# Storing and fetching y at the end of the state-space stage: each fetch moved behind the next group's store

**Profiler page.** How to read it: one execution, slowest core, us unless ns; L and a number is a source line. 1 busy time by engine, 2 the same in 40 slices (tenths; PEclk the granted TensorE clock), 3 DMA queues, 4 the chain that set the end, 5 groups by cost and what they waited for, 6 DMA issues and landing times.

```text
span 1309.6 us, 24650 instructions
## 1 busy us (share of the span) xinstructions
PE 1266.8 (97%) x10085; PEld 1230.6 (94%) x10085; DVE 852.3 (65%) x1246; ACT 507.1 (39%) x767; POOL 345.0 (26%) x353
## 2 busy tenths in 40 slices
PE   6999999999999999999999988999999999999997
PEld 5999997789999999999999887999999999999997
DVE  5563336867788588564685596433786785785785
ACT  5311136432453453331342144223543542542553
POOL 0000005625100000899999662212000000000011
PEclk9999999999999999999999999999999999999999
DMA  6232332313323223152223996323223223223212
GB/s 163 61 87 82 85 97 74 85 47 115 94 81 91 86 81 97 49 121 81 79 82 105 174 164 149 95 80 112 65 97 97 70 92 107 80 71 113 80 65 73
DMA packets 214411, 121.98 MB, mean 93 GB/s; under 512 B 34816, under 2 KB 210616, under 8 KB 214336
## 3 DMA queue, kind: packets, MB, share of 16 engines
q1 hardware_dynamic: 213504, 120.74, 34.4%
q10 hardware_dynamic: 832, 0.21, 0.1%
HBM read 110.18 MB, written 10.75 MB: 92 GB/s over the span
## 4 chain that ended last, share of the span: by engine, by line
PE 82%; DVE 6%; DMA 3%; SPq 3%; ACT 2%; issue 2%; POOL 1%; DVEq 0%; ACTq 0%; POOLq 0%
PE ps L405 56%; PE ps L2116 19%; SPq L657 1%; DVE wlo L389 1%; SPq L692 1%; DMA d_y<-U 1%; PE ps L1859 1%; PE ps L2219 1%; DVE x L1661 1%; DMA late<-d_taps 1%; DMA xtok<-in_x_prompt 1%; PE ps L1999 0%; PE ps L2207 0%; DMA Cst<-in_state_mlstm_C 0%; PE ps L1869 0%
## 5 line engine op out<-in xcount | busy, mean ns | idle before, releaser
L405 PE MATMUL ps<-xg_hi,whi 128*128 128x288 f32 x1424 | 304.7, 294 | 1.1 <-DVE wlo L389 0.5
L405 PE MATMUL ps<-xg_hi,wlo 128*128 128x288 f32 x1424 | 304.5, 295 | 0.0
L405 PE MATMUL ps<-xg_lo,whi 128*128 128x288 f32 x1424 | 302.0, 293 | 0.0
L405 PEld LDWEIGHTS ps<-xg_hi,whi 128*128 128x128 f32 x1424 | 227.8, 188 | 2.7 <-issue 1.1
L405 PEld LDWEIGHTS ps<-xg_lo,whi 128*128 128x128 f32 x1424 | 227.4, 187 | 0.0
L405 PEld LDWEIGHTS ps<-xg_hi,wlo 128*128 128x128 f32 x1424 | 226.7, 187 | 0.0
L384 ACT ACTIVATE whi<-raw 128x1024 fp32r<-128x1024 f32 x83 | 87.7, 1058 | 269.9 <-PE ps L405 262.9
L389 DVE TENSOR_TENSOR wlo<-raw,whi 128x1024 fp32r<-128x1024 f32 x83 | 129.4, 1559 | 59.7 <-ACT whi L384 59.4
L405 PE MATMUL ps<-hid_hi,whi 128*128 128x288 f32 x640 | 137.9, 297 | 5.5 <-DVE hid_lo L1808 5.0
L405 PE MATMUL ps<-hid_lo,whi 128*128 128x288 f32 x640 | 137.0, 295 | 0.0
L405 PE MATMUL ps<-hid_hi,wlo 128*128 128x288 f32 x640 | 137.0, 295 | 0.0
(11 more groups left out here) (402 smaller groups left out, 2200.7 us busy)
## 6 DMA issues: line engine op xcount, KB each, us to landing
raw<-in_ffn_w_up SPq DMA_DIRECT2D x64, 512.0 KB, 4.0
raw<-in_ffn_w_down SPq DMA_DIRECT2D x24, 1024.0 KB, 5.0
raw<-in_mlstm_w_in SPq DMA_DIRECT2D x25, 512.0 KB, 3.8
raw<-in_ffn_w_down SPq DMA_DIRECT2D x16, 512.0 KB, 3.7
raw<-in_s_w_glu SPq DMA_DIRECT2D x16, 512.0 KB, 3.8
raw<-in_mlstm_w_out SPq DMA_DIRECT2D x8, 512.0 KB, 3.8
late<-d_taps SPq DMA_DIRECT2D x32, 128.0 KB, 6.5
d_u<-unat SPq DMA_DIRECT2D x64, 36.0 KB
```

Source lines behind the costliest of these rows:

```text
L405: last = nc.tensor.matmul(ps[:, 2 * s + c, 0:HN], w[:, s, k, :], a[:, k, c * HN:(c + 1) * HN], start=(k == 0 and n == 0), stop=(k == KT - ...
```

**Timings so far.**

| what | value |
|---|---|
| median of 3 runs (lowest to highest) | 1313.65 us (1313.62 to 1314.98) |
| profiled execution, its time | 1311.41 us |
| profiled execution, its span | 1309.6 us |
| TensorE matmul busy | 1266.8 us (97%) |
| DVE busy | 852.3 us (65%) |
| ACT busy | 507.1 us (39%) |
| TensorE granted clock, mean | 0.998 |
| chain that ended last: line 692 (issues of the stores of y) | 1% |
| chain that ended last: waits for `d_y<-U` to land | 1% |

**Task.**

```python
h_re = acr * h0r - aci * h0i + bcr
h_im = acr * h0i + aci * h0r + bci
y = (jnp.einsum('gcp,blgp->blgc', c_re.astype(f32), h_re)
     - jnp.einsum('gcp,blgp->blgc', c_im.astype(f32), h_im)
     + d_skip.astype(f32).reshape(S5_GROUPS, S5_GROUP) * u)
y = jax.nn.gelu(y.reshape(B, L, D_MODEL)).astype(x.dtype)
ag = jnp.einsum('bld,de->ble', y, w_glu)
a, g = jnp.split(ag, 2, axis=-1)
out = a * jax.nn.sigmoid(g)
```

**Modification.** SP's order of issue changes. The store of group 2 is issued right behind that of group 1. From there on the fetch of a group follows the store of the next group, instead of its own store. The load of the third slab of `w_glu` (`load_glu(0)`) stays ahead of the last fetch. The transfers, their sizes and the semaphores they wait for are the same.

```diff
--- before.py
+++ after.py
@@ -704,13 +704,18 @@
             def load_glu(i):
                 load_slab(sp, I_GLU + 2 + i, 0, slab_glu[:, :, P + D * (1 - i):2 * P + D * (1 - i)])
 
-            for n in range(len(Y_GROUPS)):
-                store_y(n, range(4) if n == 4 else range(T))
-                if n == 0:
-                    load_taps(3)
-                if n == 4:
-                    load_glu(0)
-                fetch_y(n)
+            store_y(0, range(T))
+            load_taps(3)
+            fetch_y(0)
+            store_y(1, range(T))
+            store_y(2, range(T))
+            fetch_y(1)
+            store_y(3, range(T))
+            fetch_y(2)
+            store_y(4, range(4))
+            fetch_y(3)
+            load_glu(0)
+            fetch_y(4)
             load_glu(1)
             sp.wait_ge(ssend_rows, 1)
             for hf in range(2):
```

**Outcome.** The edit hardly moved the run time (-0.42%).

The changed kernel takes 1309.21 us in the median of 8 runs (1306.18 to 1310.97), beside 1314.16 us for 8 runs of the kernel before (1312.44 to 1318.54). The ratio is 0.9958, 95% interval 0.9947 to 0.9969: 0.42% faster, or about 5.5 us (4.1 to 7.0). The profiled execution took 1306.63 us with a span of 1304.8 us, 4.8 us under the span before.

A forecast was written before the change was run, and what follows sets the result against it. Bound: one transfer queue's chain of store, landing wait and fetch before the next group. TensorE's waits of 3.62 us less 0.1 give 3.5 us, 1313.65 to about 1310.1 us; 8 times in 10 within 1309.0 to 1311.8 us.

The forecast's parts named there:

- The queue was held up by a wait that was not the store's own: Sync engine's transfer queue: store 2 stands about 5.3 us behind its data; last conversion moves from 810.94 to about 805.6.
- TensorE's waits are worth 3.62 us: Gated projection: TensorE waits for low halves 1.31 us before block 6 and 2.31 before block 7; the change removes both.
- took off 0.1 us: Scalar engine: its copies of the state outputs then stand close to the next weight split; 0.1 us deducted from the gain.
- 1.7 us of slack: Block 7 of the projection: low half there near 808.1 us, TensorE at about 809.8, so some 1.7 of 5.3 us unused.
- A late fetch 1 costs slack only: Fetch 1 behind eight stores may land later; conversions of blocks 2 and 3 end 0.71 us before the last GELU starts.
- the other side: Fetch 1 some 5 us late, TensorE idles before block 2, clock falls: about 1317 us; slower by over 0.2%: chance 0.04.

**Why the direction was right and the size too small.**

**The main cause, as shown.** The change is faster by about 5.5 us (ratio 0.9958, 0.9947 to 0.9969) because TensorE no longer waits for most of the time until the last two (6 and 7) of the eight blocks of y have come back from HBM to the gated projection. With every store and fetch left in the old order, but with blocks 6 and 7 converted from data fetched earlier, so that nothing waited for the last two fetches, the ratio was 0.9934 (0.9911 to 0.9957), and TensorE's time from the second slab of `w_glu` to the third was 10.84 us: as in the changed kernel (10.53 and 12.08 us in two executions), against 14.58 and 17.35 us in two of the kernel before.

**The queue was held up by a wait that was not the store's own: right.** The prediction said that store 2 (blocks 4 and 5) stood 5.3 us behind its data, and that ACT's last conversion of a fetched block would move by as much. After the change stores 1 and 2 are issued in one go, store 3 (block 6) begins where store 2 had begun, and the last conversion begins 6.3 us earlier (804.61, before 810.94); in a second execution of either order it is 4.7 us (807.56 and 812.30). No cost came back behind the projection: from the third slab of `w_glu` to the end the first trace of either order takes 492.5 us.

**TensorE's waits are worth 3.62 us: the step that failed.** The prediction read this term from the brackets of one execution (1.31 us before block 6, 2.31 before block 7), took off 0.1 us, and came to 3.5 us and 1310.1 us. The measured gain is about 5.5 us (4.1 to 7.0), which puts the 1313.65 us of before at 1308.1 us (1306.7 to 1309.6), where 1309.0 to 1311.8 us had been given. Two things were wrong with the term. A bracket counts idle time from a modelled end; by the starts of TensorE's products, the first traces of the two orders lie 4.05 us apart from the second slab to the third (14.58 and 10.53). And one execution does not give the size. A second execution of each lies 5.27 us apart (17.35 and 12.08): there the old order waited 5.11 us, and behind the longer wait TensorE's granted clock fell to half, so that block 7 to the third slab took 1.17 us more (4.81 and 3.64), while the new order kept a wait of 1.39 us. So the term measures 4.05 and 5.27 us in the two pairs, 4.7 us in the mean. How the timed gain divides beyond that is open.

What varied in the old order was mostly the end of the chain: from the issue of the last fetch to the conversion it feeds passed 3.62 us in the first trace (807.32 to 810.94), 4.43 us in the second, and 4.58 us in an execution in which idle transposes filled over half of the waits. A hint stood in the table of before: the profiled execution took 1311.41 us, 2.2 us under the median. It is no more than a hint, since that last execution, with waits of 5.6 us in all, was also 1.8 us under the median of its runs (1312.38 and 1314.15), and the first traced execution after the change 2.6 us under its own (1306.63 and 1309.21).

**1.7 us of slack: too much to count on.** The prediction held that block 7's low half would be there 1.7 us before TensorE needs it. In the first trace after the change block 7's low half was done at 807.27 us (805.98 + 1.29), and TensorE took it up at 808.71, so 1.44 us were spare. In the second trace the slack was gone and TensorE waited 1.39 us, as the last fetch took 5.35 us to its conversion (802.21 to 807.56).

**A late fetch 1 costs slack only: not in every execution.** Fetch 1 (blocks 2 and 3) now stands behind the eight pieces of store 2. In ACT's program the GELU of block 7 stands behind the conversions of blocks 2 and 3, which wait for that fetch. In the first trace after the change this cost nothing (2.78 us of wait, GELU at 795.98, TensorE's sums done at 795.94). In the second the wait was 3.72 us, and the GELU began at 796.71, 1.5 us after the sums were done (793.16 + 2.01 = 795.17). There the chain that ended last runs from fetch 1 through this GELU and ACT's stores of block 7 to the last fetch, so the delay is part of the 1.39 us above. The loss that was named as the other side, a fall of the clock by TensorE idling before block 2, was in no trace.

**The clock: a part stays open.** With idle transposes in over half of the two waits the ratio was 1.0004 (0.9990 to 1.0017): that brought nothing, and in its trace the clock did not fall in this stretch (1.00 from 802 to 822 us). By the interval, what the filling took away had cost under 1.3 us in the mean; the 1.17 us of one trace is not excluded. Beside the kernels with store 2 moved alone, with stores 3 and 4 moved alone, and with nothing waiting for the last fetches, the kernel before had a lower mean clock (median 0.993 over 14 runs, 0.995 to 0.9955 in the three), and among its 14 runs 0.001 less clock went with about 0.8 us more. That makes 1.5 to 2 us, an estimate from these runs, of the 6.1 to 8.7 us by which the three ratios put those kernels ahead; their traces lie only 3.2 to 5.1 us under the mean of the two of before. What lowered the clock in those runs of before is not shown.

**Not one store alone.** With store 2 moved alone the ratio was 0.9954 (0.9938 to 0.9969), with stores 3 and 4 moved alone 0.9952 (0.9933 to 0.9971). Each shortens the chain so far that the wait for block 6 all but disappears (none and 0.21 us) and the one for block 7 falls to 1.91 and 1.29 us; the timed runs do not tell either from both together, so the gain is not divided between the stores here.

**What to carry to other kernels.**

When one queue issues stores and the fetches that depend on them, the wait of a fetch holds back every store behind it whose data are already there; issue those stores first, and price the change by what the consumer waits at the end of the chain, not by how far the queue falls behind. The wait itself has to stay: the Trainium skill, "DMA: Bandwidth & Descriptors", section "Two DMAs through the same engine are not ordered", says that a dependent transfer has to wait for the first one's semaphore even on the same queue, and no run here took it away. Before a wait is read as a size from a trace, take a second trace of the same kernel: here two executions of the same instructions waited 3.62 and 5.11 us. The profiled execution's own time beside the median is a hint and no more.

**What was not expected of the hardware.**

- The time from the issue of the last fetch (288 KB, behind a slab of 512 KB in the same queue) to the conversion it feeds spread from 2.90 to 5.35 us over the traces in which that conversion waits for it: 2.90 with store 2 alone, 3.33 and 5.35 after the change, 3.62 to 4.58 in the old order, 4.88 with stores 3 and 4 alone. No run took the slab out of the way, so its share is open.
- TensorE's granted clock fell to half in different places in executions of the same instructions: at 798 to 802 us in the first trace of before, at 206 to 212 and 814 to 820 us in the second. Ahead of the fall at 814 us TensorE had waited 3.39 us. In the first trace of before it came just as the projection began and made the way to the second slab 5.49 us; in the second execution, with no fall there, 4.99 us, and 4.89 us in the first trace after the change, where the fall came earlier (from 796.9 us) and hid behind DVE's conversions. In the second trace after the change the fall came at 797.7 to 801 us and the way took 5.55 us, so such a fall comes with either order: these 0.6 us are in the difference of the two first traces and are not shown to be the change's.
